# The first score group of a neighbourhood attention moved into the projection ahead of it

## What was changed

TensorE issues the scores of the first group inside `v1`, after the first of the last pair's two units; VectorE takes their maximum there, ahead of the last eviction; ScalarE no longer waits for that eviction before its first exponential. In the first round, TensorE issues the first transposes at step 1, ahead of the wait for the last eviction and of the second group's scores, and the first values at step 2, behind the third group's scores and so ahead of the fourth's; ScalarE copies the first transposes at step 1. The last of the two loop passes of `v1` is written out on TensorE and VectorE. No work is added or left out.

```diff
--- before.py
+++ after.py
@@ -878,9 +878,11 @@
                             nc.scalar.activation(pt1[:, m, :, :], ps[:, 4 + m, :].rearrange("p (a b) -> p a b", a=4), ACT.Copy)\
                                 .then_inc(S("npt_ready"), 1)
 
-                    act.wait_ge(bank_free, PH["wo1"].pair0 + 2)
                     def step(i, w):
-                        if live(i, w - 2, KT // 2, 4):
+                        first = isinstance(i, int) and i == 0
+                        if first and w == 1:
+                            nprobs(0)
+                        elif live(i, w - 2, KT // 2, 4) and not (first and w == 2):
                             nprobs(i * 4 + (w - 2))
                         if live(i, w, KT // 2, 4):
                             q = w % 2
@@ -947,7 +949,7 @@
                             mm.then_inc(units_done, 1)
                 run(pe, ph, body)
 
-            def tokens(ph, tiles):
+            def tokens(ph, tiles, within=None):
 
                 def body(i):
                     for j in range(2):
@@ -966,7 +968,9 @@
                                     mm = nc.tensor.matmul(o, xa, wl[:, slot, kk, :], start=False, stop=s1_,
                                                           skip_group_check=True)
                             mm.then_inc(units_done, 1)
-                run(pe, ph, body)
+                            if within and (i, j, half) == (ph.iters - 1, 1, 0):
+                                within()
+                run(pe, ph, body, ph.iters - 1 if within else 0)
 
             def keep_busy(count, bank):
 
@@ -1109,8 +1113,6 @@
                 if l == 1:
                     features(PH["q1"], n, fresh=("xl_ready", XL_COUNT["m1"] - 2 * KT, 2), wide=True)
                     features(PH["k1"], NT)
-                    tokens(PH["v1"], 4)
-                    pe.wait_ge(bank_free, PH["wo1"].pair0 + 2)
                 if l == 0:
                     def project(n, part):
 
@@ -1240,22 +1242,36 @@
                         mm.then_inc(S("npv_done"), 1)
 
 
+                    def nscores(i, w):
+                        t, b, q = w % 2, w // 2, w % 2
+                        if t == 0:
+                            pe.wait_ge(S("qks_ready"), i * 2 + (b + 1))
+                        pe.wait_ge(S("ne_ready"), i * 8 + (2 * w + 2))
+                        for m in range(2):
+                            rows = slice(64 * m, 64 * m + 64)
+                            mm = nc.tensor.matmul(ps[:, 2 * q + m, :], qks[rows, b, t * P:t * P + P], qks[rows, b, SEQ:],
+                                                  start=True, stop=True)
+                        mm.then_inc(S("ns_ready"), 1)
+
+                    def first_scores():
+                        pe.wait_ge(bank_free, PH["wo1"].pair0 + 1)
+                        nscores(0, 0)
+
                     def step(i, w):
-                        if live(i, w, KT // 2, 4):
-                            t, b, q = w % 2, w // 2, w % 2
-                            if t == 0:
-                                pe.wait_ge(S("qks_ready"), i * 2 + (b + 1))
-                            pe.wait_ge(S("ne_ready"), i * 8 + (2 * w + 2))
-                            for m in range(2):
-                                rows = slice(64 * m, 64 * m + 64)
-                                mm = nc.tensor.matmul(ps[:, 2 * q + m, :], qks[rows, b, t * P:t * P + P], qks[rows, b, SEQ:],
-                                                      start=True, stop=True)
-                            mm.then_inc(S("ns_ready"), 1)
-                        if live(i, w - 2, KT // 2, 4):
+                        first = isinstance(i, int) and i == 0
+                        if first and w == 1:
+                            nturn(0, 0)
+                            pe.wait_ge(bank_free, PH["wo1"].pair0 + 2)
+                        if live(i, w, KT // 2, 4) and not (first and w == 0):
+                            nscores(i, w)
+                        if first and w == 2:
+                            nvalues(0, 0, 0)
+                        elif live(i, w - 2, KT // 2, 4):
                             nturn(i * 4 + (w - 2), w % 2)
-                        if live(i, w - 3, KT // 2, 4):
+                        if live(i, w - 3, KT // 2, 4) and not (first and w == 3):
                             nvalues(i * 4 + (w - 3), i * 2 + (w - 3) // 2, (w - 3) % 2)
 
+                    tokens(PH["v1"], 4, first_scores)
                     steps(pe, KT // 2, 4, 3, step)
                     pe.wait_ge(S("no_taken"), 2 + NA_H)
                     for t in range(2):
@@ -1466,16 +1482,18 @@
                     V.tensor_scalar(dst[:, 2 * p:2 * p + 2, 0:SEQ], pair_banks(p % 2, SEQ), 1.0, None, ALU.mult)\
                         .then_inc(bank_free, 1)
 
-            def take_tokens(ph, tiles, dst):
+            def take_tokens(ph, tiles, dst, within=None):
 
                 def body(i):
                     for j in range(2):
                         condition(ph, i, j)
+                        if within and (i, j) == (ph.iters - 1, 1):
+                            within()
                         pair_done(dve, ph, i, j)
                         V.tensor_scalar(dst[:, :, bass.ds(i * 512 + 256 * j, 256)],
                                         ps[:, 2 * j:2 * j + tiles // 2, :].rearrange("p a (b c) -> p (a b) c", b=2),
                                         1.0, None, ALU.mult).then_inc(bank_free, 1)
-                run(dve, ph, body)
+                run(dve, ph, body, ph.iters - 1 if within else 0)
 
             def take_gated(ph, n, l, w, norm):
 
@@ -1702,8 +1720,6 @@
                     for t in range(2):
                         V.tensor_tensor(bias[:, t, :, :], bias[:, t, :, :], mask[:].unsqueeze(1).to_broadcast([P, NA_H, SEQ]),
                                         ALU.add).then_inc(S("masked"), 1)
-                    take_tokens(PH["v1"], 4, v1)
-                    dve.wait_ge(S("masked"), 2)
 
                     def nmax(i, w):
 
@@ -1727,8 +1743,14 @@
                     def step(i, w):
                         if live(i, w - 4, KT // 2, 4):
                             ntake(i, w - 4)
-                        if live(i, w, KT // 2, 4):
+                        if live(i, w, KT // 2, 4) and not (isinstance(i, int) and i == 0 and w == 0):
                             nmax(i, w)
+
+                    def first_max():
+                        dve.wait_ge(S("masked"), 2)
+                        nmax(0, 0)
+
+                    take_tokens(PH["v1"], 4, v1, first_max)
 
                     link.steps(KT // 2, 4, 4, 12, step)
                     for t in range(2):
```

## What the kernel has to compute

```python
def neighbourhood_attention(h_lat, h_ctx, wqkv, rpb, wo, need_ctx_out):
    ...
    q_l, k_l, v_l = proj(h_lat)
    q_c, k_c, v_c = proj(h_ctx)
    ...
        s_band = jnp.einsum('bqhd,brkhd->bhqrk', q_row, kb).astype(f32) * scale + bias.astype(f32)
        s_band = jnp.where(col_mask, s_band, -jnp.inf)
        s_ctx = jnp.einsum('bqhd,bchd->bhqc', q_row, k_c).astype(f32) * scale
        s = jnp.concatenate([s_band.reshape(B, NA_HEADS, GRID_W, wr * GRID_W), s_ctx], axis=-1)
        p = jax.nn.softmax(s, axis=-1).astype(v_c.dtype)
    ...
        return (jnp.einsum('bhqrk,brkhd->bqhd', p_band, vb)
                + jnp.einsum('bhqc,bchd->bqhd', p_ctx, v_c))
    ...
    y_l = o_l.transpose(1, 0, 2, 3, 4).reshape(B, N, D_MODEL) @ wo
```

## Where the time went without the edit

| what | value |
|---|---|
| median of 3 runs | 1500.24 us (1499.7 to 1502.86) |
| the profiled execution | 1499.36 us, its span in the trace 1497.6 us |
| TensorE matmul busy | 1432.7 us, 96% of the span |
| VectorE busy | 685.6 us, 46% |
| ScalarE busy | 611.3 us, 41% |
| GpSimd busy | 798.2 us, 53% |

### One profiled run, no edit

The page is one execution under the profiler, slowest core; times in us unless marked ns, Lnnn a source line. Parts: engine busy times, 40 slices in busy tenths (PEclk is TensorE's granted clock), DMA queues, the critical chain, the costliest instruction groups (busy, mean ns, idle before and its releaser), DMA issues.

```text
span 1497.6 us, 26263 instructions
## 1 busy us (share of the span) xinstructions
PE 1432.7 (96%) x9304; PEld 1275.3 (85%) x9304; DVE 685.6 (46%) x1325; ACT 611.3 (41%) x971; POOL 798.2 (53%) x370
## 2 busy tenths in 40 slices
PE   8998999999999999797999999999899899999998
PEld 7998899999877788585888888888789778899997
DVE  5874655555434444726556555332414263311111
ACT  6445544544524444624323232322321255444452
POOL 4775488795444544141534444544364122588895
PEclk8999999999999999999999999999999999999999
DMA  7643477785322222013564555553293001355563
GB/s 297 220 138 126 141 281 270 283 298 180 120 84 77 66 84 73 13 56 105 186 214 169 199 192 197 190 188 127 64 256 105 28 14 42 127 183 182 182 206 103
DMA packets 82167, 227.22 MB, mean 152 GB/s; under 512 B 23872, under 2 KB 29248, under 8 KB 81856
## 3 DMA queue, kind: packets, MB, share of 16 engines
q1 hardware_dynamic: 81664, 224.91, 43.8%
q10 hardware_dynamic: 448, 1.57, 0.5%
HBM read 222.26 MB, written 1.05 MB: 149 GB/s over the span
## 4 chain that ended last, share of the span: by engine, by line
PE 51%; issue 22%; POOL 18%; DVE 3%; ACT 2%; SPq 1%; POOLq 0%; DMA 0%; ACTq 0%; DVEq 0%
POOL wl L492 18%; PE ps L923 13%; PE ps L924 13%; PE ps L925 13%; PE ps L966 1%; PE ps L965 1%; PE ps L964 1%; PE ps L1237 1%; PE ps L1161 1%; PE ps L1251 1%; PE ps L1187 1%; PE ps L988 1%; PE ps L1229 1%; DVE y L1328 1%; SPq L385 1%
## 5 line engine op out<-in xcount | busy, mean ns | idle before, releaser
L492 POOL TENSOR_TENSOR wl<-raw,wh 128x1024 fp32r<-128x1024 f32 x310 | 742.8, 2416 | 611.1 <-ACT wh L565 610.1
L923 PE MATMUL ps<-xh,wh 128*128 128x256 f32 (+1 forms) x1728 | 564.5, 327 | 25.7 <-POOL wl L492 11.0
L924 PE MATMUL ps<-xl,wh 128*128 128x256 f32 (+1 forms) x1728 | 558.1, 323 | 0.0
L925 PE MATMUL ps<-xh,wl 128*128 128x256 f32 (+1 forms) x1728 | 557.6, 323 | 0.0
L565 ACT ACTIVATE wh<-raw 128x1024 fp32r<-128x1024 f32 x310 | 319.7, 1055 | 308.7 <-PE ps L925 198.8
L923 PEld LDWEIGHTS ps<-xh,wh 128*128 128x128 f32 x1728 | 333.1, 193 | 65.5 <-POOL wl L492 16.8
L925 PEld LDWEIGHTS ps<-xh,wl 128*128 128x128 f32 x1728 | 333.2, 193 | 24.0
L924 PEld LDWEIGHTS ps<-xl,wh 128*128 128x128 f32 x1728 | 333.4, 193 | 22.9
L923 PE MATMUL ps<-fh,wh 128*128 128x256 f32 (+1 forms) x528 | 168.8, 320 | 1.7 <-POOL wl L492 1.7
L924 PE MATMUL ps<-fl,wh 128*128 128x256 f32 (+1 forms) x528 | 168.6, 319 | 0.0
L925 PE MATMUL ps<-fh,wl 128*128 128x256 f32 (+1 forms) x528 | 168.6, 319 | 0.0
(11 more groups left out here) (197 smaller groups left out, 1633.7 us busy)
## 6 DMA issues: line engine op xcount, KB each, us to landing
raw<-wall SPq DMA_DIRECT2D x310, 512.0 KB, 4.0
ada_late<-wada SPq DMA_DIRECT2D x56, 512.0 KB, 3.5
ada<-wada SPq DMA_DIRECT2D x40, 512.0 KB, 4.0
bias<-rpb SPq DMA_DIRECT2D x16, 256.0 KB, 6.4
h<-xin SPq DMA_DIRECT2D x2, 1024.0 KB, 7.1
sww<-qk SPq DMA_DIRECT2D x32, 64.0 KB, 2.0
csb<-cond SPq DMA_DIRECT2D x1, 1024.0 KB, 7.7
sw<-u ACTq DMA_DIRECT2D x2, 512.0 KB, 6.7
```

What stands on the lines that cost most here:

```text
L492: nc.gpsimd.tensor_tensor(wl[:, slot, :, :], raw[:, slot, :, :], wh[:, slot, :, :].bitcast(F32), ALU.subtract).then_inc(lo_ready, 1)
L923: nc.tensor.matmul(o, wa, xa, start=start, stop=False, skip_group_check=True)
L924: nc.tensor.matmul(o, wa, xb, start=False, stop=False, skip_group_check=True)
L925: return nc.tensor.matmul(o, wb, xa, start=False, stop=stop, skip_group_check=True)
```

## On the chip

Run time stayed within half a per cent, down by 0.28%.

The changed kernel takes 1496.43 us (median of 20 runs, 1491.79 to 1500.43); the kernel before took 1500.49 us beside it (1493.65 to 1504.46). The ratio is 0.9972 with a 95% interval of 0.9961 to 0.9982, so 2.7 to 5.9 us are gone, 4.1 by the medians.

The account below looks back on a forecast made before the run. One TensorE chain of scores, transposes and values sets the time; only its fill can be saved. At full clock 1500.24 - 4.4 is about 1495.9 us, or 1497.6 if the clock falls (one in four); predicted 1496.0, range 1494.6 to 1498.2.

Parts of the forecast that it names:

- The maximum and exponential of the first group hide under the projection's last 48 matmuls.: Value projection: 1.06 us of scores go ahead of these matmuls; input copies done by 1169.44, so maxima and exponentials hide.
- The way to the slower side: Scores inside the projection find copies or banks unready; TensorE stops 5.11 us, clock falls: 1503.5 us; slower 0.04.
- The first transposes run during the last eviction, the first values during the wait for the second exponential.: Fill: transposes run during the eviction starting near 1188.3; third scores and first values fill the wait; fourth scores at 1194.69.
- The fifth scores start at 1196.8 us, that is 21.1 us after the third eviction.: End of the fill: fourth scores at 1194.69, then 1.06 scores and 1.03 transposes; fifth start at 1196.8 instead of 1201.24.
- The clock stays up, three times in four.: Fill gaps of about 0.4 and 1.1 us: TensorE's clock falling there, for 1497.6 us, was given one in four.
- The sum of 4.4 us: Fill: saving at full clock, fifth scores' start 1201.24 - 1196.8, taking 1500.24 to about 1495.9 us.
- The price: Fill: if TensorE's clock falls over the idle gaps as before, 3.80 x 0.45, about 1.7 us, goes back.
- Later stages only shift.: Everything after the fifth scores' start: moves earlier with the 4.4 us saved there, otherwise unchanged.

Follow-up runs that it names:

- the four variants: Changed kernel with only the hoist, 1498.14 us; kernel before with early first values, 1502.05; idle matmuls filling gaps in changed kernel, 1494.91, and in kernel before, 1497.80.

## Looking back

### Why the prediction was right, and where it was off

It was forecast that the kernel goes from 1500.24 to 1496.0 us; it went to 1496.43, and the difference lies within what the runs can tell. **The main cause is the order of the fill.** The first group of scores moved into the value projection, the first transposes into its last eviction, and the first values into the wait for the second group's exponential, so that TensorE idled 1.46 us in the fill instead of 4.56. The stretch from the projection's third eviction to the fifth group's scores took 22.67 us instead of 25.45, with the lower TensorE clock in part of both; with idle matmuls in the gaps of both kernels, and the clock up in both, 21.07 instead of 23.81. That is 2.7 to 2.8 us in either pair. What makes up the rest of the 4.1 us between the medians is not shown; the interval of 2.7 to 5.9 us holds 2.8 alone, and also 2.8 with a gain of clock.

- *The maximum and exponential of the first group hide under the projection's last 48 matmuls.* This held: the exponential was through at 1183.81 us, the projection ended at 1185.78, and TensorE went on to the first transposes without a gap. The way to the slower side, that these scores find something unready, did not arise: they started with no idle time before them. Its 1503.5 us is 0.8 more than its terms give (1495.9 + 5.11 + 1.7 = 1502.7).
- *The first transposes run during the last eviction, the first values during the wait for the second exponential.* This held, and it carries more than the hoist. With only the first scores moved the stretch took 24.41 us, 1.04 less than before; the order behind it gave the other 1.74. The early values without the moved scores gave nothing (25.79 us), because the wait that they fill, 1.92 us with only the scores moved, arises only then.
- *The fifth scores start at 1196.8 us, that is 21.1 us after the third eviction.* In a second trace of the changed kernel, where the clock stayed up, it was 21.06. That the sum fits so closely is luck in part, as two of its terms were off by 0.18 us and cancel. The scores inside the projection were counted at 1.06 us, but the last eviction came 12.76 us after the third instead of 11.52, 1.24 later; and from the second scores to the fourth it took 4.93 us instead of 5.11.
- *The clock stays up, three times in four.* This was the weak step. The sum of 4.4 us takes a kernel before at the lower clock and a changed kernel at the upper one. In two traces of the changed kernel with the same gaps of 0.44 and 1.02 us the clock fell once and stayed up once. The price was sized rightly at about 1.7 us: it measured 1.61 (22.67 - 21.06 between these two traces). (The 1.91 us of eight slow transposes was set against 1.03, the time from start to start; in the measure of the 1.91 the usual figure is 1.09. The price does not rest on it.) So against the one trace of the kernel before, at the lower clock, the change gained 2.8 us in one execution and 4.4 in the other. In how many executions the clock stays up, in either kernel, is left open, and the times do not tell 2.8 from 4.4. That the forecast of 1496.0 came so close to the median is therefore no proof of this step.
- *Later stages only shift.* The steady loop (41.99 us against 41.98) and everything behind the attention (233.33 against 233.38) did only shift. The end of the attention between them, which the change does not touch, took 18.80 us in the first trace of the changed kernel and 21.08 in the second, against 21.07 before.

The 7.6 us by which the first two traces differ would have misled. Of them 2.5 lie ahead of all that was reordered, and 2.3 at the end of the attention.

The Trainium skill, in "TensorE: Matmul & The Clock Gate", section "What's actually happening", says that the clock gate of TensorE knows two levels only, and that one kernel showed different numbers of matmuls at the lower level from run to run, at its start. The two traces of the changed kernel agree that the runs of one kernel differ, and here they differ in its middle: fourth scores of 2.08 us in one and 1.13 in the other, behind the same wait of 1.02 us.

### What to carry to other kernels

Where a pipelined loop follows a stage that keeps TensorE full, put the loop's first link into that stage; then look for the wait that appears behind it and move ready work there. Here the second step was worth more (1.74 us) than the first (1.04), and its early values nothing without it. Read such a gain at a like clock: the same reordering came to 2.78 us with the lower clock in part of both traces, 2.74 with the clock up in both, and 4.39 across them. Where the fill leaves gaps that can't be closed, a few idle matmuls may be worth a trial. With the gaps of the unchanged order filled the stretch took 1.64 us less at a granted clock of 1.00, but that is one trace of each, and the changed kernel reached the same clock once without them.

### What the runs showed of the hardware that was not expected

- The same gaps do not bring the lower clock of TensorE each time. Behind the same two gaps of 0.44 and 1.02 us it fell in one execution of the changed kernel (0.65 granted over 4 us) and stayed at 1.00 in another.
- The part of the kernel that none of these kernels reorders is itself unsteady: the third eviction of the value projection started at 1173.21, 1175.72, 1178.30, 1178.32, 1178.45, 1181.20 and 1182.74 us in the seven traces (the kernel before, the changed one twice, and the four variants), a spread of 9.5 us. The stretch behind it took 21.06 us in the changed kernel and 21.07 with its gaps filled, where the granted clock was 1.00, but 22.67 in the other trace of the changed kernel, where the clock fell. A gain of a few microseconds is read from such a stretch, with the granted clock beside it, not from two spans.
